# A new order of weight chunks: a gate block moves into the group of the memory values, and two blocks take turns later

## The chip, the cores and the metric

The kernel runs one program on all 8 cores of a Trainium2 chip, each core with its own TensorE (matmul), VectorE, ScalarE, GpSimd, SyncE and 16 DMA engines. The metric is the device time of the slowest core. Before the change the median of three runs is 293.28 us (292.97 to 293.64). Rows of the profile abbreviate: PE is TensorE, PEld its weight loads, DVE VectorE, ACT ScalarE, POOL GpSimd, SP SyncE, which issues most DMAs.

## The reference, cut to what matters

One decoder layer for 512 prompt positions and 8 sample rows. One projection of the normalised input `h` feeds three gated branches and three merge gates:

```python
h = rmsnorm(x, g_norm[l])
a_u, a_v, a_z, b_q, b_k, b_v, b_gd, b_z, c_q, c_z, gl = split_proj(h, w_in[l])
a_u, a_v = gelu(a_u), gelu(a_v)
vn = layernorm(a_v, ln_v_g[l], ln_v_b[l])           # the position norm
out_a = a_u * spatial_mix(vn, w_s, b_s) * silu(a_z)
out_b = gla_out(gla_chunked(...), gn_g, b_z)         # gated linear attention
mk, mv = mem_kv(mem, g_mem[l], w_mem_kv[l])          # memory keys and values
out_c = cross_attn(c_q, mk, mv) * silu(c_z)
gates = sigmoid(gl + b_gate)                         # three gates: A, B, C
x = x + sum(gates * einsum(branch outs, w_branch)) @ w_out
```

## The kernel before, in words

Each core computes 64 prompt rows and one sample row, in float32. All weights of the layer stream through every core. A block is one weight matrix: the projections K, Q, BZ, CQ, CZ, V, AZ, AU and AV, the gates GA, GB and GC, the memory keys MK and values MV, the branch projections PA, PB and PC, and OUT. A block is cut into chunks of 1 MB (1024 KB on the chip); most blocks have four, written here AU0 to AU3. A chunk is two units, so a block of four chunks has units 0 to 7.

`GROUPS` lists the blocks that take turns, chunk by chunk; from it come `CHUNKS` and `UNITS`, the one order that every engine follows. Chunk c lies in slot c mod 7 of `raw`. SyncE (`load`, L293 to L311) issues chunk c once chunk c-7 is used up: its last unit multiplied (`unit_done`), or, for the blocks in `PARTED` (K, MK, MV), its last unit split (`lo_done`); for the blocks in `ROW_SUMMED` also its last unit summed (`row_summed`). SyncE works in order, so one late slot holds back every later load.

Per unit TensorE runs `project` and then `hooks` (small matmuls and transposes). ScalarE and VectorE walk through the same units, each with hooks of its own. Ahead of its hooks, ScalarE makes the high part of the unit four places ahead if that is a split one (`hi`, L432), and VectorE the low part (`lo`, L1218), which TensorE needs for MK and MV. For a row-summed block VectorE multiplies each weight row by the sample's input and adds it up (`row_add`, L1245 for the first unit, L1248 for the others); TensorE joins the sums over partitions later (`row_joined`, a matmul at L706 from `ones`). Each engine is in order, so a hook that waits holds back everything behind it.

Three hooks matter here. At MV unit 3, ScalarE waits until TensorE has finished that unit and then reads the values out (L592). At unit 7 of a gate, ScalarE waits for the unit and applies the sigmoid (`rows_out`, L495). After PB unit 7, TensorE multiplies probabilities with memory values (`memory_values`), for which ScalarE copies the turned probabilities out (`pt_ready`, L506).

The position norm is a chain over three engines: AV's eight units end, ScalarE applies the gelu to the rows (L616) and to the joined sample row (`avs`, L606), VectorE takes statistics, ScalarE the root (L622), VectorE scales (L1509 to L1512) and forms `smp_var` (L1515 to L1517), which TensorE sums over partitions at GA unit 6 (L1158, after a first sum at GA unit 4, L1155).

The results of the projections lie in two pairs of PSUM banks. A block that takes over a pair waits until the block before it there has been read out (`pair_free`); AU is followed by GC in one pair, PB by GA in the other.

Of the kernel before, what the change touches and what calls it, by code (L numbers as in the profile page):

```python
# [62 lines left out]
BLOCKS = {"K": 2, "Q": 2}  # L63
for _name in ("BZ", "CQ", "CZ", "V", "GB", "MK", "MV", "PB", "AU", "AV", "AZ", "GC", "PC", "GA", "PA", "OUT"):
    BLOCKS[_name] = 4
GROUPS = [("K",), ("Q",), ("BZ",), ("CQ",), ("CZ",), ("V",), ("GB", "AZ", "MK"), ("MV", "AU", "PB"), ("AV", "GC"), ("GA",),
          ("PC",), ("PA",), ("OUT",)]
CHUNK = 2048
UNIT = CHUNK // 2
CHUNKS = [(name, c) for names in GROUPS for c in range(BLOCKS[names[0]]) for name in names]  # L70
UNITS = [(name, 2 * c + i) for name, c in CHUNKS for i in range(2)]
AT = {u: place for place, u in enumerate(UNITS)}
NCHUNKS, NUNITS = len(CHUNKS), len(UNITS)

# [6 lines left out]

ROW_SUMMED = ("CZ", "AZ", "AU", "AV", "GC", "PC")
ROW_UNITS = [place for place in range(NUNITS) if UNITS[place][0] in ROW_SUMMED]
JOINED = {("V", 1): "CZ", ("MK", 6): "AZ", ("PB", 7): "AU", ("GC", 7): "AV", ("GA", 0): "GC", ("PA", 4): "PC"}

GATES = {"GA": 0, "GB": 1, "GC": 2}
MERGED = ("PB", "PC", "PA")
# [20 lines left out]
def bass_rows_step(nc, weights, xt, xrows, xres, memt, prm_in, con_in, turn_in, wgd_in, up_in, bgate_in, gng_in, lng_in,  # L110
                   lnb_in, gf_in, wst_in, s0_in, kct_in, vc_in, y_out, st_out, mk_out, mv_out, ss_out, vn_out):
    with ExitStack() as ctx:
# [179 lines left out]
        def _(sp):  # L292
            def load(c):  # L293

                if c >= RAW_SLOTS:
# [5 lines left out]
                    if last in ROW_UNITS:  # L301
                        sp.wait_ge(row_summed, ROW_UNITS.index(last) + 1)
                name, j = CHUNKS[c]
                w = weights[name]
# [109 lines left out]
        def _(act):  # L414
# [93 lines left out]
            def hooks(name, n):  # L508
# [92 lines left out]
                if name == "AV" and n == 2:  # L601
                    act.wait_ge(sem("branch_turned"), 2)
                    turned_out(turned[:, 0, :], "branch_ready")
                if name == "GC" and n == 7:
                    act.wait_ge(rows_joined, ROW_SUMMED.index("AV") + 1)
                    A(avs, ps[:, AV_ROW, 0:QW], ACT.Gelu_apprx_tanh, scale=smp_r).then_inc(sem("avs_read"), 1)  # L606
                if name in GATES and n == 7:
# [5 lines left out]
                if name == "AV" and n == 7:  # L613
                    act.wait_ge(unit_done, AT["AV", 7] + 1)
                    for half in range(2):
                        A(av[:, half * HALF:(half + 1) * HALF], ps[:, 4 + half, :], ACT.Gelu_apprx_tanh,  # L616
                          scale=rr[:, R_AV:R_AV + 1]).then_inc(sem("av_read"), 1)
                if name == "GA" and n == 0:
                    sample_out("GC", sbz, ACT.Sigmoid)
                if name == "GA" and n == 1:  # L620
                    act.wait_ge(sem("ln_stats"), 1)
                    A(ln_inv, mean_var[:, 1:2], ACT.Sqrt, bias=eps).then_inc(sem("ln_root"), 1)  # L622
                if name == "GA" and n == 6:
# [5 lines left out]
                    rows_out("AZ", sz, ACT.Silu)  # L629
                if name == "MK" and n == 7:  # L630
                    sample_out("AZ", sz, ACT.Silu)
                if name == "AV" and n == 0:
                    sample_out("AU", gu, ACT.Gelu_apprx_tanh)
                if name == "PC" and n == 5:
                    act.wait_ge(sem("branch_turned"), 3)
# [42 lines left out]
        def _(pe):  # L678
# [491 lines left out]
            for name, n in UNITS:  # L1170
                if (name, n) == ("Q", 0):
                    pe.wait_ge(sem("xo_ready"), 8)
                if (name, n) == ("V", 0):
                    pe.wait_ge(sem("u_read"), KT)
                if (name, n) in (("PB", 0), ("PC", 0), ("PA", 0)):
                    pe.wait_ge(sem("branch_ready"), MERGED.index(name) + 1)
                if (name, n) == ("PA", 0):
                    for k in range(KT):
                        ins = last_branch(0, k)
                        if (name, k) in JOINED:  # L1180
                            row_joined(JOINED[name, k])
                    ins.then_inc(sem("pa_first"), 1)
                if name == "OUT":
                    continue
                project(name, n)
                if (name, n) in JOINED and name != "PA":
                    if name == "GC":
                        pe.wait_ge(sem("branch_ready"), 2)
                    row_joined(JOINED[name, n])
                hooks(name, n)  # L1190
# [11 lines left out]
        def _(dve):  # L1202
            V = nc.vector
# [196 lines left out]
            def hooks(name, n):  # L1400
# [87 lines left out]
                if name == "AV" and n == 0:  # L1488
                    dve.wait_ge(sem("wst_loaded"), 16)
                    V.tensor_tensor(wst[:, :, :], wst[:, :, :], mix_mask.unsqueeze(1).broadcast_to([P, AH, OWN]),  # L1490
                                    ALU.mult).then_inc(sem("wst_ready"), 1)
                if name == "GA" and n == 0:
                    for a in range(2):
                        dve.wait_ge(sem("av_read"), a + 1)
                        V.bn_stats(bn[:, a, :], av[:, a * HALF:(a + 1) * HALF]).then_inc(sem("bn_done"), 1)
                    dve.wait_ge(sem("bn_done"), 2)
                    V.bn_aggr(mean_var, bn).then_inc(sem("ln_stats"), 1)
                    dve.wait_ge(sem("avs_read"), 1)
                    link(V.bn_stats(bns[:, 0, :], avs))
                    V.bn_aggr(mean_var_s, bns).then_inc(sem("lns_stats"), 1)  # L1500
                if name == "GC" and n == 0:
# [1 line left out]
                    for block_name in ("AU", "AZ"):  # L1503
                        read_out(dve, block_name)
                    V.tensor_tensor(gu, gu, sz, ALU.mult).then_inc(sem("gates_ready"), 1)
                if name == "GA" and n == 1:
                    dve.wait_ge(sem("ln_root"), 1)
                    dve.wait_ge(sem("ln_loaded"), 32)
                    link(V.reciprocal(ln_inv, ln_inv))  # L1509
                    link(V.scalar_tensor_tensor(out=av, in0=av, scalar=mean_var[:, 0:1], in1=lng, op0=ALU.subtract, op1=ALU.mult))  # L1510
                if name == "GA" and n == 2:
                    V.scalar_tensor_tensor(out=av, in0=av, scalar=ln_inv, in1=lnb, op0=ALU.mult, op1=ALU.add).then_inc(sem("vn_ready"), 1)  # L1512
                if name == "GA" and n == 5:
                    dve.wait_ge(sem("smp_mean_summed"), 1)
# [216 lines left out]
```

## Time and profile before

| | |
|---|---|
| median of three runs | 293.28 us |
| profiled execution | 292.22 us, slowest core (core 5) 290.4 us from its first to its last instruction |
| cores 0 to 7 | 286.1, 288.4, 286.7, 289.7, 286.7, 290.4, 284.7, 290.2 us |
| TensorE busy | 274.6 us (95%) |
| VectorE busy | 158.8 us (55%) |
| ScalarE busy | 98.7 us (34%) |
| DMA | 84.26 MB, mean 290 GB/s |
| chain that ended last | TensorE 78%, VectorE 8%, DMA 8% |

The chain of waits follows the work that ended last back from the end; a share of it is time that would have to go for the kernel to end earlier. The timeline gives each instruction or run of equal ones with its start, its duration, and in brackets the idle time before it with what ended it. The ends of matmuls are modelled, so distances are taken from start to start.

### The profile page before, as it was taken

To read this page: it belongs to the slowest core of one execution; us is meant where nothing else is said; L and a number is where in the kernel's file an instruction comes from. 1 tells how busy PE (TensorE), PEld (TensorE's weight loads), DVE (VectorE), ACT (ScalarE), POOL (GpSimd) and SP (SyncE) were. 2 spreads that over 40 slices of the span, in tenths; PEclk is the share of its full clock that TensorE was granted. 3 is DMA by queue.
4 is the path that set the end of the run, shared out by engine and by line. 5 is a ranking of instruction groups with operands and counts; after the bars stand their busy time and mean duration, and the time that the engine had idled before them with its cause. 6 is when DMAs were issued, how large, how long until landed. Compare 5 with 4: busy or idle time off the path is not lost.

```text
span 290.4 us, 6441 instructions; the slowest of 8 cores (284.7 to 290.4 us)
## 1 busy us (share of the span) xinstructions
PE 274.6 (95%) x2835; PEld 166.4 (57%) x2835; DVE 158.8 (55%) x221; ACT 98.7 (34%) x158; POOL 37.8 (13%) x68
## 2 busy tenths in 40 slices
PE   8199999999989999999999999999999999997993
PEld 7199988434645456475774865565543334444451
DVE  0486802449553553667467642178079974694313
ACT  2568032787300028550534430460501043310122
POOL 0387003003200050102000000100043000000000
PEclk9869999999999999999999999999999999999998
DMA  5999999999999989997999997649999999999901
GB/s 144 292 343 305 291 325 326 209 354 329 340 326 309 313 291 316 331 322 230 311 308 329 314 364 263 239 135 295 329 340 273 346 341 340 329 330 316 341 29 37
DMA packets 20212, 84.26 MB, mean 290 GB/s; under 512 B 2333, under 2 KB 2341, under 8 KB 17624
## 3 DMA queue, kind: packets, MB, share of 16 engines
q1 hardware_dynamic: 17256, 73.57, 78.4%
q0 software_dynamic: 2848, 10.15, 11.8%
q8 instruction: 22, 0.36, 0.5%
q10 hardware_dynamic: 80, 0.13, 0.1%
q14 instruction: 6, 0.05, 0.1%
HBM read 82.72 MB, written 1.12 MB: 289 GB/s over the span
## 4 chain that ended last, share of the span: by engine, by line
PE 78%; DVE 8%; DMA 8%; ACT 3%; issue 2%; SPq 0%; DVEq 0%
PE ps L698 26%; PE ps L686 25%; PE ps L706 14%; PE ps L1045 6%; DMA raw<-in_w_OUT 4%; DMA ra<-in_xt 3%; DVE ra L1248 2%; DVE ra L1308 2%; PE ps L984 1%; PE ps L1030 1%; DVE ra L1327 1%; ACT ra L464 1%; PE ps L961 1%; ACT ra L472 1%; PE ps L1064 1%
## 5 line engine op out<-in xcount | busy, mean ns | idle before, releaser
L698 PE MATMUL ps<-raw,xo 128*32 128x512 f32 (+1 forms) x576 | 70.0, 572 | 0.0
L1218 DVE TENSOR_TENSOR w_lo<-raw,w_hi 128x1024 fp32r<-128x1024 f32 x20 | 24.7, 1241 | 30.2 <-ACT w_hi L432 30.2
L1248 DVE SCALAR_TENSOR_TENSOR ra<-raw,xs,ra 128x1024 f32<-128x1024 f32 x28 | 35.9, 1281 | 1.7
L698 PE MATMUL ps<-raw,turned 128*32 128x256 f32 (+1 forms) x384 | 31.9, 451 | 2.3 <-DMA raw<-in_w_PA 1.7
L706 PE MATMUL ps<-raw,xs 128*32 128x256 f32 (+1 forms) x384 | 28.7, 361 | 0.0
L698 PEld LDWEIGHTS ps<-raw,xo 128*32 128x32 f32 x576 | 16.8, 109 | 20.1 <-issue 14.8
L432 ACT ACTIVATE w_hi<-raw 128x1024 fp32r<-128x1024 f32 x20 | 20.5, 1057 | 20.5 <-DMA raw<-in_w_K 8.4
L686 PE MATMUL ps<-xg_lo,w_hi 128*128 128x258 f32 x64 | 19.4, 304 | 6.4 <-DVE xg_lo L1252 6.4
L706 PEld LDWEIGHTS ps<-raw,xs 128*32 128x32 f32 x384 | 13.0, 110 | 20.2 <-issue 18.6
L698 PEld LDWEIGHTS ps<-raw,turned 128*32 128x32 f32 x384 | 12.0, 110 | 15.6 <-issue 8.0
L1045 PE MATMUL ps<-ra 128*128 128x320 f32 x64 | 18.8, 442 | 0.8 <-DVE ra L1349 0.8
L686 PE MATMUL ps<-xg_hi,w_lo 128*128 128x258 f32 x64 | 19.3, 301 | 0.0
L686 PE MATMUL ps<-xg_hi,w_hi 128*128 128x258 f32 x64 | 19.2, 299 | 0.0
L686 PE MATMUL ps<-mem_lo,w_hi 128*128 128x256 f32 x64 | 18.7, 292 | 0.0
L686 PE MATMUL ps<-mem_hi,w_lo 128*128 128x256 f32 x64 | 18.1, 283 | 0.0
L686 PE MATMUL ps<-mem_hi,w_hi 128*128 128x256 f32 x64 | 18.1, 282 | 0.0
L1045 PEld LDWEIGHTS ps<-ra 128*128 128x128 f32 x64 | 11.7, 190 | 9.9 <-DVE mkv L1356 3.4
L686 PEld LDWEIGHTS ps<-xg_lo,w_hi 128*128 128x128 f32 x64 | 13.3, 208 | 6.6 <-issue 6.6
L706 PE MATMUL ps<-raw,xo 128*32 128x512 f32 x128 | 14.7, 593 | 0.0
L686 PEld LDWEIGHTS ps<-mem_lo,w_hi 128*128 128x128 f32 x64 | 12.2, 191 | 4.2 <-issue 3.3
L706 PE MATMUL ps<-raw,turned 128*32 128x256 f32 x192 | 13.7, 380 | 0.0
L686 PEld LDWEIGHTS ps<-xg_hi,w_lo 128*128 128x128 f32 x64 | 13.4, 209 | 0.0
(281 smaller groups left out, 430.6 us busy)
## 6 DMA issues: line engine op xcount, KB each, us to landing
raw<-in_w_BZ SPq DMA_DIRECT2D x4, 1024.0 KB, 35.2
raw<-in_w_CQ SPq DMA_DIRECT2D x4, 1024.0 KB, 14.9
raw<-in_w_CZ SPq DMA_DIRECT2D x4, 1024.0 KB, 14.7
raw<-in_w_V SPq DMA_DIRECT2D x4, 1024.0 KB, 23.3
raw<-in_w_GB SPq DMA_DIRECT2D x4, 1024.0 KB, 9.5
raw<-in_w_AZ SPq DMA_DIRECT2D x4, 1024.0 KB, 8.2
raw<-in_w_MK SPq DMA_DIRECT2D x4, 1024.0 KB, 7.7
raw<-in_w_MV SPq DMA_DIRECT2D x4, 1024.0 KB, 13.2
```

The lines of the kernel that those rows point to most:

```text
L432: A(w_hi[:, n % UNIT_SLOTS, :], src, ACT.Copy).then_inc(hi_done, 1)
L464: A(zb[:, h, 0:T], ps[:, 4 + h, :], ACT.Abs, bias=bg[:, h:h + 1]).then_inc(sem("z_abs"), 1)
L472: A(z, z, ACT.Exp, scale=-1.0).then_inc(sem("z_exp"), 1)
L686: ins = MM(out, left, right, start=start and n == 0, stop=stop and n == 2, skip_group_check=True)
L698: ins = MM(ps[r0:r0 + REP, b, cols], left[half][:, part * REP:(part + 1) * REP], right[half], start=start, stop=stop, skip_group_check=True)
L706: ins = MM(ps[q * REP:(q + 1) * REP, b, cols], left[q], right[q], start=start, stop=stop, skip_group_check=True)
L961: ins = TRP(ps[:, 6, i * P:(i + 1) * P], rows[:, i * P:(i + 1) * P], ident)
L984: ins = MM(ps[0:2 * RANK, 6 + s, 0:SPAN], wgd_parts[:, k, :], x[:, k, s * SPAN:(s + 1) * SPAN], start=(k == 0 and part == 0), stop=(k == K ...
L1045: ins = MM(ps[:, 4 + d % 4, 0:MIXED], xr[:, j, d * P:(d + 1) * P], at[:, j, :], start=(j == 0), stop=(j == NT - 1))
L1218: V.tensor_tensor(w_lo[:, n % UNIT_SLOTS, :], src, f32(w_hi[:, n % UNIT_SLOTS, :]), ALU.subtract).then_inc(lo_done, 1)
L1248: V.scalar_tensor_tensor(out=sums, in0=w, scalar=x, in1=sums, op0=ALU.mult, op1=ALU.add).then_inc(row_summed, 1)
L1308: link(V.tensor_tensor_scan(out=g[:, 0:T], data0=g[:, 0:T], data1=zb[:, h, 0:T], initial=0.0, op0=ALU.add, op1=ALU.subtract))
```

## The change

The table of groups is replaced by an order written out. AU and GC share the group of MV and PB, two chunks of them in each round; AV and GA take turns; the rest of GA follows. From chunk 32 on, by chunk:

```
chunk   before                       now
32-35   MV0 AU0 PB0 MV1              MV0 AU0 AU1 PB0
36-39   AU1 PB1 MV2 AU2              MV1 AU2 AU3 PB1
40-43   PB2 MV3 AU3 PB3              MV2 GC0 GC1 PB2
44-47   AV0 GC0 AV1 GC1              MV3 GC2 GC3 PB3
48-51   AV2 GC2 AV3 GC3              AV0 AV1 GA0 AV2
52-55   GA0 GA1 GA2 GA3              AV3 GA1 GA2 GA3
56-67   PC0 to PC3, PA0 to PA3, OUT0 to OUT3 in both
```

The number of chunks, matmuls and sums is the same. The hooks move with the order: the joins of the row sums (`JOINED`), the sample's part of AU and GC, the gelu of the sample row, and the position norm, whose statistics now stand at GA unit 2 instead of 0, with the steps behind them at units 3 and 4 instead of 1 and 2.

```diff
-GROUPS = [("K",), ("Q",), ("BZ",), ("CQ",), ("CZ",), ("V",), ("GB", "AZ", "MK"), ("MV", "AU", "PB"), ("AV", "GC"), ("GA",),
-          ("PC",), ("PA",), ("OUT",)]
+         + in_turn("GB", "AZ", "MK") + in_turn("MV", "AU", "AU", "PB", times=2) + in_turn("MV", "GC", "GC", "PB", times=2)
+         + in_turn("AV", "AV", "GA", times=2) + in_turn("GA", times=2) + in_turn("PC") + in_turn("PA") + in_turn("OUT"))
...
-JOINED = {("V", 1): "CZ", ("MK", 6): "AZ", ("PB", 7): "AU", ("GC", 7): "AV", ("GA", 0): "GC", ("PA", 4): "PC"}
+JOINED = {("V", 1): "CZ", ("MK", 6): "AZ", ("MV", 4): "AU", ("AV", 0): "GC", ("GA", 2): "AV", ("PA", 4): "PC"}
...
-                if name == "GC" and n == 7:
+                if name == "GA" and n == 2:
                     act.wait_ge(rows_joined, ROW_SUMMED.index("AV") + 1)
                     A(avs, ps[:, AV_ROW, 0:QW], ACT.Gelu_apprx_tanh, scale=smp_r).then_inc(sem("avs_read"), 1)
...
-                if name == "GA" and n == 0:
+                if name == "AV" and n == 1:
                     sample_out("GC", sbz, ACT.Sigmoid)
-                if name == "GA" and n == 1:
+                if name == "GA" and n == 3:
                     act.wait_ge(sem("ln_stats"), 1)
...
-                if name == "AV" and n == 0:
+                if name == "MV" and n == 5:
                     sample_out("AU", gu, ACT.Gelu_apprx_tanh)
...
-                if name == "GA" and n == 0:
+                if name == "GA" and n == 2:
                     for a in range(2):
                         dve.wait_ge(sem("av_read"), a + 1)
```

The first place is VectorE from the readout of the last memory keys into the group of MV. `ra<-raw,xs` rows are row sums, here of AU; `w_lo` rows are the low parts, the first two of them for MV units 2 and 3, the next two for MV units 4 and 5. Before:

```order
L1365 TENSOR_TENSOR mkv<-ps,cqt_pt 128x512 [waits unit_done]
L1245 TENSOR_SCALAR ra<-raw,xs 128x1024 [waits rows_joined,w_loaded5]
L1218 TENSOR_TENSOR w_lo<-raw,w_hi 128x1024 [waits hi_done]
L1248 SCALAR_TENSOR_TENSOR ra<-raw,xs,ra 128x1024 [waits row_summed,w_loaded5]
L1218 TENSOR_TENSOR w_lo<-raw,w_hi 128x1024 [waits hi_done]
L1248 SCALAR_TENSOR_TENSOR ra<-raw,xs,ra 128x1024 [waits row_summed,w_loaded1]
L1218 TENSOR_TENSOR w_lo<-raw,w_hi 128x1024 [waits hi_done]
L1248 SCALAR_TENSOR_TENSOR ra<-raw,xs,ra 128x1024 [waits row_summed,w_loaded1]
L1218 TENSOR_TENSOR w_lo<-raw,w_hi 128x1024 [waits hi_done]
```

Now, at the same place:

```order
L1373 TENSOR_TENSOR mkv<-ps,cqt_pt 128x512 [waits unit_done]
L1253 TENSOR_SCALAR ra<-raw,xs 128x1024 [waits rows_joined,w_loaded5]
L1256 SCALAR_TENSOR_TENSOR ra<-raw,xs,ra 128x1024 [waits row_summed,w_loaded5]
L1256 SCALAR_TENSOR_TENSOR ra<-raw,xs,ra 128x1024 [waits row_summed,w_loaded6]
L1226 TENSOR_TENSOR w_lo<-raw,w_hi 128x1024 [waits hi_done]
L1256 SCALAR_TENSOR_TENSOR ra<-raw,xs,ra 128x1024 [waits row_summed,w_loaded6]
L1226 TENSOR_TENSOR w_lo<-raw,w_hi 128x1024 [waits hi_done]
L1256 SCALAR_TENSOR_TENSOR ra<-raw,xs,ra 128x1024 [waits row_summed,w_loaded2] x2
L1256 SCALAR_TENSOR_TENSOR ra<-raw,xs,ra 128x1024 [waits row_summed,w_loaded3]
L1226 TENSOR_TENSOR w_lo<-raw,w_hi 128x1024 [waits hi_done]
L1256 SCALAR_TENSOR_TENSOR ra<-raw,xs,ra 128x1024 [waits row_summed,w_loaded3]
L1226 TENSOR_TENSOR w_lo<-raw,w_hi 128x1024 [waits hi_done]
```

Three row sums stood ahead of the third low part before; seven stand there now.

The second place is ScalarE from the readout of the second half of the memory values (L592, now L600) to the copy of the turned cross-attention rows. `sbz` is GC's gate, `cqt_pt` the copy of the turned probabilities, `ra` AU's rows. Before:

```order
L592 ACTIVATE mkv<-ps,small 128x512 [waits unit_done,rm_ready]
L592 ACTIVATE mkv<-ps,small 128x512
L495 ACT_TABLE_LOAD
L495 ACTIVATE ra<-ps,small 128x512 [waits unit_done]
L506 ACTIVATE cqt_pt<-ps 128x768 [waits p_turned]
L503 ACTIVATE ra<-ps,small 128x256 [waits rows_joined]
L506 ACTIVATE turned<-ps 128x768 [waits branch_turned]
```

Now:

```order
L600 ACTIVATE mkv<-ps,small 128x512 [waits unit_done,rm_ready]
L600 ACTIVATE mkv<-ps,small 128x512
L503 ACT_TABLE_LOAD [waits unit_done]
L503 ACTIVATE sbz<-ps,small 128x512 [waits outb_ready]
L514 ACTIVATE cqt_pt<-ps 128x768 [waits p_turned]
L511 ACTIVATE sbz<-ps,small 128x256 [waits rows_joined]
L514 ACTIVATE turned<-ps 128x768 [waits branch_turned]
```

Ahead of the copy of the probabilities there was AU's readout, with a table load that waits for nothing; now it is GC's, with a table load that waits for GC's last unit.

## Rows read from the trace of the kernel before

**Rows 1.** The view of the cores: span and mean granted clock.

```profile
core 7: 290.2 us, clock 0.985
```

**Rows 2.** Waits of TensorE, core 7, from 126 us on: total, times, longest.

```profile
PE ps L698 <- DMA raw<-in_w_PA: 1.4, 2, 0.7
...
PE ps L698 <- DMA raw<-in_w_OUT: 0.5, 1, 0.5
```

**Rows 3.** Timeline of TensorE, core 5: start, duration, instruction [idle before it, releaser].

```profile
263.08 0.64 PE L698 MATMUL ps<-raw,turned 128*32 128x256 f32 x8 [0.65 <-DMA raw<-in_w_PA]
...
266.53 0.64 PE L698 MATMUL ps<-raw,turned 128*32 128x256 f32 x8 [1.08 <-DMA raw<-in_w_PA]
...
273.22 1.93 PE L698 MATMUL ps<-raw,turned 128*32 128x256 f32 x32 [0.58 <-DMA raw<-in_w_OUT]
```

**Rows 4.** Windows: length, busy of PE, PEld, DVE, ACT, POOL; clock, DMA share, GB/s.

```profile
184.00:190.00 6.00, 6.00 (x56) 2.52 (x54) 1.96 (x2) 4.18 (x5) 1.09 (x2) 1.00 0.44 176
```

**Rows 5.** Timeline of SyncE: the issue of PB3, PA3 and OUT1.

```profile
190.54 0.37 SPq L311 DMA_DIRECT2D raw<-in_w_PB  x1
...
254.73 0.37 SPq L311 DMA_DIRECT2D raw<-in_w_PA  x1
...
260.29 0.34 SPq L307 DMA_DIRECT2D raw<-in_w_OUT  x1
```

**Rows 6.** DMA issues, PB3 and PB1 alone: size, us from issue to landing.

```profile
raw<-in_w_PB SPq DMA_DIRECT2D x1, 1024.0 KB, 6.5
...
raw<-in_w_PB SPq DMA_DIRECT2D x1, 1024.0 KB, 8.9
```

**Rows 7.** Timeline of VectorE in the group of MV.

```profile
188.04 1.23 DVE L1218 TENSOR_TENSOR w_lo<-raw,w_hi 128x1024 fp32r<-128x1024 f32 x1 [11.66 <-ACT w_hi L432]
```

**Rows 8.** Timeline of ScalarE at MV unit 3.

```profile
185.80 1.27 ACT L592 ACTIVATE mkv<-ps,small 128x512 f32<-128x512 f32 x2 [13.25 <-PE ps L686]
```

**Rows 9.** Timeline of TensorE: PB unit 0, MV unit 2, AU unit 4.

```profile
174.24 1.04 PE L698 MATMUL ps<-raw,turned 128*32 128x512 f32 x8
...
176.93 0.50 PE L686 MATMUL ps<-w_hi,mem_lo 128*128 128x512 f32 x1
...
185.63 1.92 PE L698 MATMUL ps<-raw,xo 128*32 128x512 f32 x16
```

**Rows 10.** The chain of waits: one GA unit, prompt rows and sample row.

```profile
239.08 0.86 PE ps L698 x8
239.94 0.43 PE ps L706 x8
```

**Rows 11.** Timeline of ScalarE at GA unit 7 and PC unit 5.

```profile
250.41 1.28 ACT L495 ACT_TABLE_LOAD   x1 [2.53 <-PE ps L706]
...
252.30 0.47 ACT L503 ACTIVATE gate<-ps,small 128x256 f32<-128x256 f32 x1
256.31 0.81 ACT L506 ACTIVATE turned<-ps 128x768 f32<-128x768 f32 x1 [3.55 <-PE ps L963]
```

**Rows 12.** Timeline of TensorE: AV's join, sums of the norm, the mixing.

```profile
236.75 0.61 PE L706 MATMUL ps<-ra,ones 128*32 128x256 f32 x8
...
244.17 0.38 PE L1155 MATMUL ps<-small,ones 128*128 128x1 f32 x2
...
247.20 0.38 PE L1158 MATMUL ps<-small,ones 128*128 128x1 f32 x2
...
250.12 1.06 PE L698 MATMUL ps<-ra,mkv 128*32 128x128 f32 x32
```

**Rows 13.** Timeline of ScalarE in the norm: the sample row's gelu, the root.

```profile
237.43 0.47 ACT L606 ACTIVATE ra<-ps,small 128x256 f32<-128x256 f32 x1 [2.17 <-PE ps L706]
...
241.58 0.29 ACT L622 ACTIVATE small<-small 128x1 f32<-128x1 f32 x1
```

**Rows 14.** Timeline of VectorE in the norm: the inverse root, `smp_var`.

```profile
241.91 0.17 DVE L1509 RECIPROCAL small<-small 128x1 f32<-128x1 f32 x1 [3.33 <-ACT small L622]
...
245.01 0.22 DVE L1517 SCALAR_TENSOR_TENSOR small<-small 128x1 f32<-128x1 f32 x1
```

More of the change, by code:

```diff
@@ L65, with in_turn @@
     BLOCKS[_name] = 4
-GROUPS = [("K",), ("Q",), ("BZ",), ("CQ",), ("CZ",), ("V",), ("GB", "AZ", "MK"), ("MV", "AU", "PB"), ("AV", "GC"), ("GA",),
-          ("PC",), ("PA",), ("OUT",)]
 CHUNK = 2048
 UNIT = CHUNK // 2
-CHUNKS = [(name, c) for names in GROUPS for c in range(BLOCKS[names[0]]) for name in names]
+def in_turn(*names, times=4):
+    return [name for _ in range(times) for name in names]
+ORDER = (in_turn("K", times=2) + in_turn("Q", times=2) + in_turn("BZ") + in_turn("CQ") + in_turn("CZ") + in_turn("V")
+         + in_turn("GB", "AZ", "MK") + in_turn("MV", "AU", "AU", "PB", times=2) + in_turn("MV", "GC", "GC", "PB", times=2)
+         + in_turn("AV", "AV", "GA", times=2) + in_turn("GA", times=2) + in_turn("PC") + in_turn("PA") + in_turn("OUT"))
+CHUNKS = [(name, ORDER[:place].count(name)) for place, name in enumerate(ORDER)]
 UNITS = [(name, 2 * c + i) for name, c in CHUNKS for i in range(2)]
@@ L80 @@
 RAW_SLOTS, UNIT_SLOTS, AHEAD = 7, 3, 4
-ROW_SUMMED = ("CZ", "AZ", "AU", "AV", "GC", "PC")
+ROW_SUMMED = ("CZ", "AZ", "AU", "GC", "AV", "PC")
 ROW_UNITS = [place for place in range(NUNITS) if UNITS[place][0] in ROW_SUMMED]
-JOINED = {("V", 1): "CZ", ("MK", 6): "AZ", ("PB", 7): "AU", ("GC", 7): "AV", ("GA", 0): "GC", ("PA", 4): "PC"}
+JOINED = {("V", 1): "CZ", ("MK", 6): "AZ", ("MV", 4): "AU", ("AV", 0): "GC", ("GA", 2): "AV", ("PA", 4): "PC"}
 GATES = {"GA": 0, "GB": 1, "GC": 2}
@@ L1186, in _ @@
                 if (name, n) in JOINED and name != "PA":
-                    if name == "GC":
+                    if name == "GA":
                         pe.wait_ge(sem("branch_ready"), 2)
@@ L1505, in hooks @@
                     V.tensor_tensor(gu, gu, sz, ALU.mult).then_inc(sem("gates_ready"), 1)
-                if name == "GA" and n == 1:
+                if name == "GA" and n == 3:
                     dve.wait_ge(sem("ln_root"), 1)
@@ L1510, in hooks @@
                     link(V.scalar_tensor_tensor(out=av, in0=av, scalar=mean_var[:, 0:1], in1=lng, op0=ALU.subtract, op1=ALU.mult))
-                if name == "GA" and n == 2:
+                if name == "GA" and n == 4:
                     V.scalar_tensor_tensor(out=av, in0=av, scalar=ln_inv, in1=lnb, op0=ALU.mult, op1=ALU.add).then_inc(sem("vn_ready"), 1)
```

## The prediction

> **What bounds the kernel now.** I read the view of the cores first: the slowest in the profiled execution are core 5 (290.4 us, the page's span) and core 7 (290.2 us) [rows 1]. Then I read TensorE's waits late in the program. From 126 us to nearly the end it works without a pause, then waits three times on core 5: 0.65 and 1.08 us for weights of PA and 0.58 us for OUT, 2.31 us together [rows 3]. On core 7 these are 1.4 + 0.5 = 1.9 us [rows 2]. So the kernel is bound by TensorE with a little DMA on top: whatever feeds it better can give back about 2 us and no more, since the change takes no matmul away.
>
> Next I asked why the weights are late there although the DMA engines were free earlier. In the window from 184 to 190 us they are busy for 0.44 of the time [rows 4], 3.4 us of loads that are never made up. The cause reads backwards over three engines. SyncE issues PB3 only at 190.54 [rows 5], since its slot held AU1, whose last row sum stands on VectorE behind a low part (`w_lo`) that waited 11.66 us for ScalarE [rows 7]. ScalarE had waited 13.25 us for TensorE to end MV unit 3 [rows 8]. A readout hook on ScalarE thus shuts a slot of AU, and SyncE with everything behind it. PB3 lands at 190.54 + 6.5 = 197.0 [rows 5, 6]; OUT1, 22 chunks later, at 273.2 [rows 3]: 76.2 / 22 = 3.46 us per chunk. The late start is carried to the end.
>
> **The change part by part.** *Slots in the group of MV.* ScalarE still waits at MV unit 3, but seven row sums of AU now stand ahead of the low part that hangs on it instead of three, and the slot behind the stall belongs to chunks that TensorE itself still has to use. TensorE's position decides. It ends AU units 0 and 1 at 174.24, where PB unit 0 starts before [rows 9]; that frees chunk 40's slot. AU units 2 and 3 add 2 x 0.86 us (a row-summed unit has only the prompt part of rows 10), so that MV unit 2 starts at 176.93 + 1.72 = 178.65 [rows 9], and by then chunks 40 to 43 are issued. The first lands at 174.24 + 6.5 = 180.7 and three more at 3.46 us each: chunk 43 lands at 191.1 instead of 197.0, 5.9 us earlier. MV units 2 and 3 with what lies between them take 185.63 - 176.93 = 8.70 us [rows 9]; AU units 4 and 5 end at 178.65 + 8.70 + 1.72 = 189.07, chunk 44 is issued there and lands at 195.6, so this pause costs the stream 195.6 - 191.1 - 3.46 = 1.0 us. Chunks have the same number in both orders from 56 on, so OUT1 would land at 191.1 + 1.0 + 22 x 3.46 = 268.2.
>
> *When it is needed.* Without its three waits TensorE would ask for PA3 at 266.53 - 0.65 - 1.08 = 264.80 and for OUT1 at 273.22 - 2.31 = 270.91 [rows 3]. The issue of both hangs on row sums of PC, which the change does not touch: 254.73 and 260.29 [rows 5]. They landed late because earlier loads stood in the queue. With a short queue a chunk takes 6.5 to 8.9 us [rows 6]: PA3 lands at 261.2 to 263.6, OUT1 at 266.8 to 269.2. Both are early by 1.2 us or more. So I take all of the 2.31 us (1.9 on core 7) as gone; the ends are 0 and 2.31.
>
> *The probabilities' copy.* `memory_values` needs `pt_ready` from ScalarE. Ahead of it now stands GC's gate, whose table load waits for GC's last unit; before, AU's load there waited for nothing. The same readout at GA shows the times: TensorE goes on at 250.12 [rows 12], the load starts 0.29 us later and what follows the 512-column sigmoid starts at 252.30, 2.18 us after TensorE went on; the copy takes 0.81 us [rows 11]: ready at 2.99. TensorE meanwhile has two units of PB, 2 x 1.29 = 2.58 us [rows 10]. It waits 0.4 us, with the restart about 0.5. Bounds: 0, if the load runs ahead of its unit, and 1.3, if the copy also slips by the length of the load [rows 11]. I take 0.5, since the rows show that load behind its unit.
>
> *The position norm.* AV now ends right ahead of GA unit 2. Count from there. TensorE: GA unit 2 (1.29), join (0.43), GA units 3 and 4 (2.58), and 0.11 to the first sum at L1155, as after GA unit 4 before; from it to L1158 3.03 us (247.20 - 244.17) [rows 10, 12]: 7.44. The chain: the join starts at 1.29, the sample row's gelu 0.68 later (237.43 - 236.75) and takes 0.47 [rows 12, 13]; table load 1.28 [rows 11]; root to inverse root 0.33, inverse root to the end of `smp_var` 245.01 + 0.22 - 241.91 = 3.32 [rows 13, 14]: 1.29 + 0.68 + 0.47 + 1.28 + 0.33 + 3.32 = 7.37. Before, `smp_var` ended 1.97 us ahead of L1158; now it is a tie. I charge 0.1 us for this; from here on each us that the chain slips is a us of TensorE. Bounds: 0 and, by one more table load, 1.2.
>
> *What costs nothing.* GC takes over AU's banks at its unit 0; AU's sample part is joined after MV unit 4 and read out while MV unit 5 runs. GA takes PB's banks after four units of AV. The low parts for MV unit 4: ScalarE is free at about 178.65 + 8.70 + 1.4 = 188.8, high and low part take 1.0 and 1.23 us, so 191.1, and TensorE arrives at 189.07 + 1.72 + 2.58 = 193.4; 2.3 us of cover. AV's row sums have GA's units between them, so VectorE is ahead of AV's last unit. GpSimd's loads for the end wait for `pv_done`, which comes later, but are first read after OUT.
>
> *The sum.* Core 5: 290.4 - 2.31 + 0.5 + 0.1 = 288.7. Core 7: 290.2 - 1.9 + 0.6 = 288.9, now the slowest. The slowest core falls by 1.5 us: 292.22 becomes 290.7 in the profiled execution. The median of the runs shown, 293.28, lies 1.06 above that execution; with the same step it becomes 291.8.
>
> **Rivals.** *The loads stay late (no change).* SyncE now waits for TensorE through each of three pairs of MV units and through AV's first units, four pauses, of which I priced the first at 1.0 us and the others at nothing. OUT1 at 268.2 has 2.7 us to spare, 3.3 with the new 0.6 us of waits. If the other three cost 1.5 to 1.9 us each, OUT1 lands 4.4 to 5.6 us later, TensorE waits 1.1 to 2.3 us for it and 0.6 elsewhere, against 2.31 before: within 0.6 us of the old time, 293.3. For it: the DMA engines are nearly full from 196 us on, so what is lost late can't be made up. Against it: when a pause starts, the other slots hold loads that are still on their way.
>
> *The queue runs dry (slower).* The same place, and it decides from 1.9 us a pause upwards. At 2.6 us each OUT1 lands 7.8 us later, at 276.0; TensorE waits 4.5 + 0.6 us against 2.31, 2.8 slower: 296.1. For it: a pause at a pair of MV units lasts 5 to 9 us, two chunks of the stream or more. Against it: the first pause, with the longest stretch of TensorE in it (8.70 us), comes to 1.0 us.
>
> *A switch of tables costs twice (slower).* If ScalarE stood still as long again at each load, the copy and the norm's root would each come 1.28 us later: waits of 1.8 and 1.2 us, 3.0 together. Core 7 ends at 290.2 - 1.9 + 3.0 = 291.3, 0.9 above the slowest before: 294.2. Against it: from the load's start at 250.41 to the second activation at 252.30 are 1.89 us [rows 11], of which 1.28 are the load; the 0.61 left is less than a first activation and such a stop would take. The Trainium skill (ScalarE: Activation LUTs, What ACT_TABLE_LOAD costs) puts a switch at about 1.28 us and a drain of about 1.38 us on top; the trace agrees with the first figure [rows 11] and shows no drain behind the load. By that page the sum would end about 1.1 us above the old time.
>
> **How the numbers follow.** Forecast 0.62, no change 0.20, dry queue 0.12, tables 0.03, others 0.03. This kernel's runs tell 0.2% (0.6 us) from no change. The forecast is faster by more than that; half of the others too: faster 0.64, same 0.20, slower 0.16. The forecast alone spans 290.4 (core 7's waits and the 1.06 us of the median all go, nothing new is paid) to 292.6. Up to 293.8 it takes in no change as well, with 0.15 left out above and little below.
>
> **What would show it.** Right: SyncE issues chunk 43 by about 179 and the DMA share between 184 and 190 rises; the waits for PA and OUT are gone; `memory_values` waits about 0.5 us for ScalarE; L1158 waits less than 0.3. Wrong: waits for weights of PA or OUT of 1 us or more, or any wait of TensorE over 1 us from AV to PC.

## The result, and the profile after

The changed kernel takes 290.37 us (median of 5), the kernel before 293.28 us: a ratio of 0.9904, 95% interval 0.9876 to 0.9931, or 2.8 us less by the ratio (2.0 to 3.6) and 2.9 by the medians. I had forecast 1.5 us less, 291.8 us. One of the five executions took 314.76 us, with two cores at a granted clock below 0.9; it is left out of the comparison, as such runs are everywhere below.

The view of the cores of the changed kernel (span, granted clock), for [rows 1]:

```profile
core 2: 288.6 us, clock 0.986
...
core 5: 286.9 us, clock 0.987
...
core 7: 285.3 us, clock 0.992
```

The slowest core is now core 2, and cores 5 and 7 are in the middle and the fastest. The list of TensorE's waits from 126 us on reads the same on every core (total, times, longest); it stands against [rows 2]:

```profile
PE ps L1205 <- ACT mkv L673: 0.8, 1, 0.8
PE ps L706 <- ACT cqt_pt L514: 0.3, 1, 0.3
```

The waits for PA and OUT are gone. The first line was there before too; the second is the new wait of `memory_values`. In TensorE's timeline of core 2 (start, duration, instruction, in brackets the idle time before it) the stretch of [rows 3] has no bracket any more. L706 and L714 of the changed kernel are L698 and L706 of the kernel before:

```profile
267.28 2.34 PE L706 MATMUL ps<-raw,turned 128*32 128x256 f32 x40
...
270.14 3.23 PE L706 MATMUL ps<-raw,turned 128*32 128x256 f32 x56
...
273.67 1.93 PE L714 MATMUL ps<-raw,turned 128*32 128x256 f32 x32
```

Chunk 43, which was PB3 before, is PB2 in the new order; the chunk behind it is MV3. SyncE issues the two at these times (start, duration; [rows 5]); the transfers follow in the view of DMA issues (size, us from issue to landing; [rows 6]):

```profile
179.60 0.49 SPq L319 DMA_DIRECT2D raw<-in_w_PB  x1
...
189.69 0.34 SPq L315 DMA_DIRECT2D raw<-in_w_MV  x1
```

```profile
raw<-in_w_PB SPq DMA_DIRECT2D x1, 1024.0 KB, 12.5
...
raw<-in_w_MV SPq DMA_DIRECT2D x1, 1024.0 KB, 7.3
```

And the windows of core 2 (length, busy time of PE, PEld, DVE, ACT, POOL, clock, DMA share, GB/s), the first one against [rows 4]:

```profile
184.00:190.00 6.00, 6.00 (x52) 3.20 (x48) 0.00 (x0) 2.12 (x4) 1.09 (x2) 1.00 0.98 339
190.00:196.00 6.00, 6.00 (x57) 2.98 (x48) 4.59 (x5) 5.50 (x10) 0.00 (x0) 1.00 0.90 246
```

Chunk 43 is issued 10.9 us earlier than before and lands at 192.1, not 197.0; the share from 184 to 190 us is 0.98, not 0.44. ScalarE and VectorE are stalled about as long as before, with no harm, since the row sums that SyncE needs there are done ahead of the stall (timelines of the two, core 2; [rows 7, 8]):

```profile
187.88 1.27 ACT L600 ACTIVATE mkv<-ps,small 128x512 f32<-128x512 f32 x2 [14.92 <-PE ps L694]
```

```profile
190.12 1.23 DVE L1226 TENSOR_TENSOR w_lo<-raw,w_hi 128x1024 fp32r<-128x1024 f32 x1 [10.54 <-ACT w_hi L440]
```

The page's chain that ended last, by engine, has more of TensorE than the 78% of before:

```profile
PE 85%; DMA 9%; ACT 2%; DVE 1%; issue 0%; SPq 0%; DVEq 0%; ACTq 0%
```

**The measure for the experiments.** The whole time also holds the start: in the profiled executions of the two kernels the cores begin their first large matmul anywhere between 11.2 and 13.9 us, and which core is late changes from one execution to the next. So I compare two stretches that TensorE's starts bound on every core: from the first matmul of the values (`w_hi,mem_lo`) to the mixing (`ra,mkv`), and from there to the last sums (`small,con`). On core 2 of the changed kernel:

```profile
166.24 0.40 PE L694 MATMUL ps<-w_hi,mem_lo 128*128 128x512 f32 x1
...
251.26 1.06 PE L706 MATMUL ps<-ra,mkv 128*32 128x128 f32 x32
...
282.89 0.41 PE L1205 MATMUL ps<-small,con 128*64 128x1 f32 x8
```

251.26 - 166.24 = 85.02 and 282.89 - 251.26 = 31.63 us. The same on all cores of the two kernels, worked out in this way:

```
                    values to mixing   mixing to last sums, cores 0 to 7
before              84.24 to 84.29     32.70 33.79 33.25 34.39 32.60 34.55 31.89 34.33
changed             84.97 to 85.02     31.62 to 31.63 on every core
```

The group itself became 0.73 us longer, the end 0.3 to 2.9 us shorter. Before, the cores 1, 3, 5 and 7 began their first large matmul last (12.1 to 13.9 us, the others 11.5 to 12.0) and also lost most at the end (2.2 to 2.9 us): in this execution a late start was paid for twice. In the changed kernel it is paid for once. Why the late cores lost more stays open: with block AU alone drawn together (experiment 3) core 3 began first, at 11.1 us, and lost 1.0 us, core 5 last, at 13.3 us, and lost 0.8.

### The profile page after: what moved, and what is told of

It reads as the page before. It is cut to its first block, busy times and chain, and to the rows that moved or that the text cites. A ratio compares the mean times of both kernels' runs of the same rounds, so it can differ in the third digit from the quotient of the medians.

```text
span 288.6 us, 6443 instructions; the slowest of 8 cores (285.3 to 288.6 us)
## 1 busy us (share of the span) xinstructions
PE 273.1 (95%) x2835; PEld 164.6 (57%) x2835; DVE 158.9 (55%) x221; ACT 101.7 (35%) x160; POOL 37.7 (13%) x68
## 3 DMA queue, kind: packets, MB, share of 16 engines
q0 software_dynamic: 2848, 10.15, 12.1%
## 4 chain that ended last, share of the span: by engine, by line
PE 85%; DMA 9%; ACT 2%; DVE 1%; issue 0%; SPq 0%; DVEq 0%; ACTq 0%
PE ps L706 32%; PE ps L694 25%; PE ps L714 15%; PE ps L1053 6%; DMA raw<-in_w_CQ 6%; DMA ra<-in_xt 4%; PE ps L992 1%; PE ps L1038 1%; PE ps L969 1%; PE ps L1072 1%; ACT L503 0%; DVE ra L1353 0%; PE ps L971 0%; PE ps L981 0%; PE ps L1019 0%
## 5 line engine op out<-in xcount | busy, mean ns | idle before, releaser
L706 PE MATMUL ps<-raw,xo 128*32 128x512 f32 (+1 forms) x576 | 69.3, 572 | 1.0 <-DMA raw<-in_w_CQ 1.0
L706 PE MATMUL ps<-raw,turned 128*32 128x256 f32 (+1 forms) x384 | 31.6, 451 | 0.0
L706 PEld LDWEIGHTS ps<-raw,xo 128*32 128x32 f32 x576 | 16.7, 109 | 22.3 <-issue 16.0
L714 PE MATMUL ps<-raw,xs 128*32 128x256 f32 (+1 forms) x384 | 28.6, 361 | 0.0
L714 PEld LDWEIGHTS ps<-raw,xs 128*32 128x32 f32 x384 | 13.0, 110 | 20.2 <-issue 18.6
L706 PEld LDWEIGHTS ps<-raw,turned 128*32 128x32 f32 x384 | 12.1, 110 | 12.2 <-issue 6.3
L714 PE MATMUL ps<-raw,xo 128*32 128x512 f32 x128 | 14.5, 593 | 0.0
L714 PE MATMUL ps<-raw,turned 128*32 128x256 f32 x192 | 13.7, 380 | 0.0
L694 PE MATMUL ps<-w_hi,mem_lo 128*128 128x512 f32 x32 | 13.3, 415 | 0.1
```

Of the source, the lines that this page charges most:

```text
L694: ins = MM(out, left, right, start=start and n == 0, stop=stop and n == 2, skip_group_check=True)
L706: ins = MM(ps[r0:r0 + REP, b, cols], left[half][:, part * REP:(part + 1) * REP], right[half], start=start, stop=stop, skip_group_check=True)
L714: ins = MM(ps[q * REP:(q + 1) * REP, b, cols], left[q], right[q], start=start, stop=stop, skip_group_check=True)
```

## The experiments

They ran on three chips, each set beside runs of the kernel before. Its median was 293.76 us on the first chip, 291.43 us on the second, and 310.2 us on the third, which granted TensorE a mean clock of about 0.9 in every execution. So sets are compared within a chip, and between the first two chips only by the stretches, where the clock was 1.00. The traces of the kernel before are from the set of the result and from the third chip; none was taken in the sets of the first and second.

**1. The group without the turns, and the turns without the group (first chip).**

```diff
# the group alone, against the changed kernel
-         + in_turn("AV", "AV", "GA", times=2) + in_turn("GA", times=2) + ...
+         + in_turn("AV") + in_turn("GA") + ...      # norm back at GA units 0 to 2
# the turns alone, against the changed kernel
-         ... in_turn("MV", "AU", "AU", "PB", times=2) + in_turn("MV", "GC", "GC", "PB", times=2)
+         ... in_turn("MV", "AU", "PB") + in_turn("GC")
```

> The change's first half alone: GC shares the group of MV, AU and PB as in the changed kernel, but AV's four chunks run first and GA's four behind them, with the norm at GA units 0 to 2. Measured by the stretch from the first matmul of MV to the first of the two last sums over partitions (before 116.2 to 118.8 us by core, changed 116.6 on all). Theory (the stall of the slots in the MV group makes the weights late): no wait for weights of PA or OUT, stretch 116.5 to 116.7 on every core, as fast as the changed kernel. Rival (the turns of AV and GA feed the end): waits for PA and OUT of 1 us or more come back on some cores, stretch 117.5 or more there.

Measured: 290.57 us, ratio 0.9894 (0.9862 to 0.9925); 84.96 to 85.00 and 31.62 to 31.63 us on every core.

> The change's second half alone: MV, AU and PB take turns as before, GC's four chunks follow, then AV and GA by turns as in the changed kernel, with the norm at GA units 2 to 4. Theory (the stall in the MV group): the load of PB3 is still issued behind ScalarE's wait at MV unit 3, about 25 us after MV's start, and TensorE waits 1.5 to 3 us for PA and OUT on the late cores; the stretch from MV to the last sums is 117.5 us or more on some cores. Rival (the turns feed the end): no such waits, 116.7 or less on all.

Measured: 294.3 us, ratio 1.0019 (0.9995 to 1.0042); mixing to the last sums 33.3 to 36.2 us. TensorE's waits and a window on core 0 of the turns alone:

```profile
PE ps L706 <- DMA raw<-in_w_PA: 1.8, 3, 0.9
...
PE ps L706 <- DMA raw<-in_w_OUT: 0.7, 1, 0.7
```

```profile
190.00:196.00 6.00, 6.00 (x46) 4.08 (x39) 4.42 (x6) 3.54 (x9) 0.00 (x0) 1.00 0.26 81
```

The whole gain is in the group of MV. The turns of AV and GA bring nothing, and alone they leave the pause in the loads (share 0.26) and the waits.

**2. The stall alone: ScalarE's readout moved (first chip).** My forecast named one cause, a hook of ScalarE that shuts a slot of AU. In the kernel before, this moves it away and leaves the order alone:

```diff
-                if name == "MV" and n % 4 == 3:
+                if name == "AU" and n % 4 == 3:
```

> The kernel before with one hook of ScalarE moved: it reads MV's values out at AU units 3 and 7 instead of MV units 3 and 7, so that the high part of MV unit 4 (and of 5 when it may) is made ahead of its wait for TensorE. No order of chunks changes. Theory (the stall alone): AU's row sums are done when TensorE needs the slot, PB3 is issued about 3.1 us earlier, at TensorE's AU unit 3 (21.5 us after MV's start instead of 24.7), PA3 and OUT1 land 3 us earlier, the waits of 2.9 us fall to 0.3 or less on every core, and nothing is paid in the group: stretch from MV to the last sums 115.9 to 116.3 us. As fast as the changed kernel or 0.5 us faster. Rival (it takes the new order, since TensorE frees AU's slots late): waits of 1.5 us or more stay, 117.5 or more on the late cores.

Measured: 292.77 us, ratio 0.9964 (0.9937 to 0.999). The hook's part went as expected on core 5: the low part waits 0.77 us instead of 11.66, PB3 is issued 21.75 us after the first matmul of the values instead of 24.7, and the share from 184 to 190 us rises from 0.44 to 0.64 (VectorE, SyncE, window):

```profile
177.63 1.23 DVE L1218 TENSOR_TENSOR w_lo<-raw,w_hi 128x1024 fp32r<-128x1024 f32 x1 [0.77 <-ACT w_hi L432]
```

```profile
188.08 0.37 SPq L311 DMA_DIRECT2D raw<-in_w_PB  x1
```

```profile
184.00:190.00 6.00, 6.00 (x52) 2.77 (x54) 0.38 (x2) 3.70 (x8) 1.09 (x2) 1.00 0.64 223
```

But the end missed my number: mixing to the last sums is 32.59 to 34.61 us, so 1.0 to 3.0 us of waiting stay where I expected 0.3 or less. TensorE's waits on core 5 (timeline):

```profile
271.73 1.93 PE L698 MATMUL ps<-raw,turned 128*32 128x256 f32 x32 [0.58 <-DMA raw<-in_w_OUT]
...
278.82 1.93 PE L706 MATMUL ps<-raw,turned 128*32 128x256 f32 x32 [1.20 <-DMA raw<-in_w_OUT]
```

The stall is a part of the cause and not the whole. Where the lead went is seen in the landings, counted from the first matmul of the values and worked out from each chunk's issue and its time to land:

```
chunk         before, core 5   readout moved, core 5   changed, core 2
43                31.2               27.8                  25.9
50                57.6               53.0                  51.0
51                62.3               60.7                  53.8
55  GA3           75.2               73.3                  71.7
60  PA0           91.0               89.1                  87.4
65  OUT1         107.3              105.3                 104.5
```

Up to chunk 50 the moved readout is 4.6 us ahead of the kernel before; one chunk later it is 1.6 us ahead. On the mean of the cores it is 2.5 us at chunk 50, 0.6 at chunk 51 and nothing at OUT1 (106.0 against 105.8). Its issue had not moved: 51.7 to 51.8 us after the first matmul of the values on every core, in both kernels. Chunk 51 is GC3 in the old order and its slot is that of AV0, which must be multiplied and summed first. In the new order the slot is that of MV3, which is free once its last unit is split: issued at 40.8. The pause does not vanish there, it moves: AV0's slot now belongs to chunk 55, issued at 61.1 instead of 63.0, and of the 6.5 us by which the changed kernel leads the moved readout at chunk 51, 2.6 are left at chunk 55 (means of the cores). SyncE's issue of chunk 51 with the readout moved (its transfer takes 9.0 us), and in the changed kernel (the first of the two; 13.0 us):

```profile
218.06 0.37 SPq L311 DMA_DIRECT2D raw<-in_w_GC  x1
```

```profile
207.02 8.13 SPq L319 DMA_DIRECT2D raw<-in_w_AV  x2
```

**3. Block AU alone drawn together (second chip), with the changed kernel again.** If GC's place gives the rest, an order with AU drawn together but GC beside AV mends the stall and keeps the late chunk 51:

```diff
-GROUPS = [..., ("MV", "AU", "PB"), ("AV", "GC"), ("GA",), ...]
+         ... in_turn("MV", "AU", "AU", "PB", times=2) + in_turn("MV", "PB", times=2)
+         + in_turn("AV", "GC") + in_turn("GA") + ...      # AU joined after MV unit 4
```

> Only Block AU is drawn together (MV AU AU PB twice, MV PB twice), GC stays with AV as before, the norm too; AU's join follows MV unit 4. Theory: the order gives back the lead in two places, the stall of the slots at MV unit 3 and the slot of AV0, on which GC3 (chunk 51) waits. Here the first is gone and the second stays: PB3 lands by 193, the DMA share from 184 to 190 us is above 0.8, but GC3 is issued only at about 217 to 218 and TensorE still waits 0.5 to 2 us for PA and OUT on the cores that start late; mixing to the last sums 32.6 to 34 us. Rival: the stall at MV unit 3 is the whole cause, as my forecast had it: then no wait for PA or OUT is left and mixing to the last sums is 31.6 us on every core.

> The changed kernel once more, beside the next kernel on the same chip. The time from the first matmul of MV unit 0 to the last sums should again be 116.6 us on every core, with one wait of TensorE of 0.8 us for the weights' product of L1205 and 0.3 us of idle time for the copy of the probabilities. If the 2.8 us that the whole time fell by are a property of the kernel, the ratio to the kernel before lies again within 0.988 to 0.993; if part of them came from which core happened to start late, the ratio moves toward the 2.2 us that the stretch of core 5 gained, 0.9925.

Measured: AU alone 290.66 us, ratio 0.998 (0.9957 to 1.0004); the changed kernel 289.56 us, ratio 0.9948 (0.9923 to 0.9974), its stretches 84.97 to 85.02 and 31.63 us as on the other chip. With AU alone, mixing to the last sums is 31.69 to 32.68 us. The ratio of the changed kernel lies above both values that I had named (0.988 to 0.993, or 0.9925), though its interval takes in 0.9925. Core 2, issue of PB3 and of GC3 by SyncE, the window, and the wait that is left:

```profile
177.28 0.48 SPq L319 DMA_DIRECT2D raw<-in_w_PB  x1
...
215.94 0.37 SPq L319 DMA_DIRECT2D raw<-in_w_GC  x1
```

```profile
184.00:190.00 6.00, 6.00 (x55) 2.39 (x57) 2.17 (x2) 4.40 (x5) 1.08 (x2) 1.00 0.79 274
```

```profile
275.38 1.93 PE L714 MATMUL ps<-raw,turned 128*32 128x256 f32 x32 [0.19 <-DMA raw<-in_w_OUT]
```

Both places count: PB3 is early (13.3 us after the first matmul of the values), GC3 is not, and 0.1 to 1.1 us of waiting stay at the end, in pieces of 0.2 to 0.4 us from start to start, most of them too short to be listed. That is mostly less than I expected (32.6 to 34 us), and more than the 31.6 us of the rival. Putting GC into the group removes these; that it does so through chunk 51's slot is read from the issue times, no run moved that slot alone. On this chip the changed kernel gains less, 1.5 us. That the weights came less late there before is inferred below, not seen.

The mean over all cores, which a late start of one core moves little, and the mean of the slowest core:

```
                      mean of cores       slowest core
first chip   before   289.49              291.96
             readout  288.84  (-0.65)     290.94  (-1.02)
             group    287.21  (-2.28)     288.84  (-3.12)
second chip  before   287.28              289.45
             AU       286.88  (-0.40)     288.77  (-0.68)
             changed  286.51  (-0.77)     287.83  (-1.62)
```

The moved readout pays nothing in the group, AU alone pays 0.25 us, the new group 0.73. With these added, the waiting removed is an estimate of 0.65 us against 3.0 on the first chip and 0.65 against 1.5 on the second. With the group or the changed kernel the slowest core gains about 0.85 us more than the mean on either chip. That fits late cores having waited most before; no trace of the kernel before in these two sets shows it.

**4. The two costs taken away (first and second chip).** The copy of the probabilities goes ahead of GC's sigmoid, and AU's join to a place where TensorE works in float32 anyway:

```diff
-("MV", 4): "AU"
+("PB", 3): "AU"
...
-                if name == "PB" and n == 7:
+                if name == "GC" and n == 5:
                     act.wait_ge(sem("p_turned"), 1)
                     turned_out(pt, "pt_ready")
```

> The changed kernel with two hooks moved: ScalarE copies the turned probabilities at GC unit 5, ahead of GC's sigmoid, and AU's row sums are joined after PB unit 3, ahead of MV unit 4 instead of between MV units 4 and 5. Theory: the 0.45 us of memory_values' wait and about 0.2 us of going from MV's matmuls to the join and back are gone; the part from MV's start to the mixing of positions takes 84.3 us instead of 85.0, the stretch to the last sums 115.9 to 116.0, 0.6 to 0.7 us faster than the changed kernel. Rival (both are hidden by something that ends later): the part stays at 84.8 to 85.0 us.

> The copy of the probabilities at GC unit 5 and AU's join behind PB unit 3, once more, beside the changed kernel on the same chip. Theory: the stretch from MV unit 0 to the last sums is 115.8 us on every core, 0.85 less than in the changed kernel, and the whole time is 0.5 to 1.0 us below that of the changed kernel in the same rounds. Rival: the start of the slowest core decides more than the stretch, and the two can't be told apart by their whole times, difference within 0.4 us.

Measured: on the first chip 290.44 us, ratio 0.989 (0.9851 to 0.9929); on the second 288.91 us, ratio 0.9924 (0.99 to 0.9948), 0.65 us below the changed kernel in the same set. The group takes 84.13 to 84.19 us on every core, 0.84 less than in the changed kernel and 0.1 less than before the change; the mean of the cores falls by 0.84 too (286.51 to 285.67). On the first chip the whole time is level with the group alone (290.57 us), though the mean of the cores is 0.6 us lower; I put that down to late starts (one core began the values at 167.6 us), which is not shown. The version with both hooks moved is the fastest here, by the second chip's 288.91 us.

How the cost is divided: AU alone has the join inside MV but no GC ahead of the copy, and its group takes 84.50 to 84.53 us, 0.25 more than before. The join is 0.43 us of matmuls in any place; the excess is its place between two units of MV, whose matmuls read split parts in another number format. TensorE's timeline in the changed kernel (core 2) shows it: from the last matmul of MV unit 4 to the second of MV unit 5 are 1.22 us, where two such steps take 0.45 in the version with the join moved (195.15 to 195.60 on core 2 of the first chip's run). Of the difference of 0.77, 0.43 are the join and 0.34 go at the two changes between MV's matmuls and the join's; whether the number format costs it or the other tile (128*32 against 128*128), no run separates:

```profile
196.49 0.39 PE L694 MATMUL ps<-w_hi,mem_hi 128*128 128x512 f32 x1
196.80 0.64 PE L714 MATMUL ps<-ra,ones 128*32 128x256 f32 x8
...
197.71 0.39 PE L694 MATMUL ps<-w_lo,mem_hi 128*128 128x512 f32 x1
```

In the changed kernel ScalarE's and TensorE's timelines show the copy (core 2):

```profile
217.84 1.28 ACT L503 ACT_TABLE_LOAD   x1 [4.26 <-PE ps L714]
219.13 0.69 ACT L503 ACTIVATE sbz<-ps,small 128x512 f32<-128x512 f32 x1
219.72 0.80 ACT L514 ACTIVATE cqt_pt<-ps 128x768 f32<-128x768 f32 x1
```

```profile
219.69 0.61 PE L714 MATMUL ps<-raw,turned 128*32 128x256 f32 x8
220.57 1.93 PE L706 MATMUL ps<-mkv,cqt_pt 128*32 128x256 f32 x32 [0.27 <-ACT cqt_pt L514]
```

From 219.69 to 220.57 are 0.88 us where eight such matmuls take 0.43: 0.45 us lost, of which the bracket shows 0.27. With 0.34 for the join this is 0.79 of the 0.84 that this version gives back; the order itself, without the two costs, is 0.1 us shorter than before. I also tried the copy's move alone, on the third chip.

> The changed kernel with the copy of the turned probabilities at ScalarE's GC unit 5 instead of PB unit 7; AU's join stays behind MV unit 4. Theory: the wait behind the table load is 0.45 us of the 0.73 that the stretch from MV unit 0 to the mixing got longer, the join inside MV the rest; 84.5 to 84.6 us. Rival: the wait only moves (the turned probabilities are not there yet, or GC's sigmoid takes the place of the wait): 84.9 to 85.0 us.

At that chip's clock (0.90 to 0.92 on the mean) the stretch came to 92.3 to 94.2 us, so the split by it failed. Only the wait can be read (ScalarE and TensorE, core 5): the copy runs right behind the readout, 4.7 us ahead of the table load, and TensorE goes on without a break, 0.44 us after the eight matmuls began.

```profile
222.79 0.81 ACT L514 ACTIVATE cqt_pt<-ps 128x768 f32<-128x768 f32 x1
227.46 1.28 ACT L503 ACT_TABLE_LOAD   x1 [3.86 <-PE ps L714]
```

```profile
229.31 0.61 PE L714 MATMUL ps<-raw,turned 128*32 128x256 f32 x8
229.75 1.91 PE L706 MATMUL ps<-mkv,cqt_pt 128*32 128x256 f32 x32
```

**5. One more table load in the norm (second chip).** The forecast called the norm's chain a tie with TensorE.

```diff
                 if name == "GA" and n == 3:
                     act.wait_ge(sem("ln_stats"), 1)
+                    A(scratch, eps, ACT.Sigmoid).then_inc(sem("table_ready"), 1)
                     A(ln_inv, mean_var[:, 1:2], ACT.Sqrt, bias=eps).then_inc(sem("ln_root"), 1)
```

> The changed kernel with one more small sigmoid (and so two more table loads) on ScalarE right ahead of the norm's root. Nothing else moves. Theory of the tie: the chain of the norm ends where TensorE asks for it, so that TensorE now waits 1.3 to 1.6 us at L1166 and MV unit 0 to the mixing is 86.3 to 86.5 us instead of 85.0. Rival: there is slack left in the chain, and the wait is under 0.5 us. A price of a switch as the Trainium skill has it (ScalarE: Activation LUTs, What ACT_TABLE_LOAD costs: 1.28 us and a drain of 1.38 us) would make two loads and two drains out of it, each load followed by an idle stretch of that length on ScalarE.

Measured: the group takes 86.48 to 86.53 us on every core, 1.5 us more; the whole time of the profiled execution is 291.98 us, that of the changed kernel's 289.09. It is one load more, not two, since the changed kernel had one at this place. TensorE's wait (L1167 is L1166 of the changed kernel) and ScalarE's timeline, core 2:

```profile
PE ps L1167 <- DVE small L1526: 1.5, 1, 1.5
```

```profile
240.04 1.28 ACT L630 ACT_TABLE_LOAD   x1
241.34 0.20 ACT L630 ACTIVATE small<-small 128x1 f32<-128x1 f32 x1
241.56 1.28 ACT L631 ACT_TABLE_LOAD   x1
242.85 0.29 ACT L631 ACTIVATE small<-small 128x1 f32<-128x1 f32 x1
```

241.56 - 240.04 = 1.52 us were added to the chain, and TensorE loses 1.5: no slack is left there, the tie is real.

**6. Kernel before, readout and AU alone on one chip (third chip).**

> The kernel before, profiled again on the chip of the next three. On the chip of the first experiments it took 293.8 us, on that of the second ones 291.4 us, while the changed kernel took 290.4 and 289.6. Theory: the two chips differ in how late the weights of PA and OUT come, and this is what the change removes; mixing to the last sums then lies above the 31.63 us of the changed kernel by 0.3 to 1.7 us on the average of the cores if this chip takes about 291.4 us, by 1.5 to 2.5 us if it takes about 293.5 us. Rival: all stages differ between chips; then MV unit 0 to the mixing is no longer 84.24 to 84.29 us.

> The kernel before with ScalarE's readout of the values' first and second half moved from MV units 3 and 7 to AU units 3 and 7, on the same chip as the kernel before and the next one. Theory, after the first run of it: the stall of the slots at MV unit 3 goes, but GC3 still waits for AV0's slot, so that mixing to the last sums falls by 0.3 to 1.0 us on the average of the cores and stays above 32.0. Rival: the stall is the whole cause, 31.63 on every core.

> Block AU drawn together and GC left with AV, on the same chip as the two kernels above. Theory: as with the readout moved, the second place stays: mixing to the last sums falls, against the kernel before on this chip, by half or more of what the changed kernel gains (31.63 us), but stays above 31.63 by 0.1 to 1.1 us. MV unit 0 to the mixing 84.5 us. If it is 31.63 on every core, GC's place costs nothing on this chip.

This was to settle, on one chip, how the gain divides between the two places, and did not: the chip ran all at a low granted clock. The kernel before took 310.2 us, the readout moved 309.96 and 310.32 us in the two executions that can be compared, AU alone 311.06 us, ratio 1.0028 (1.0001 to 1.0055). The values to the mixing take 92.1 to 94.3 us in the kernel before, as the rival of its expectation had it. The cores, TensorE's waits and a window on core 0 of the kernel before:

```profile
core 0: 303.9 us, clock 0.913
```

```profile
PE ps L1197 <- ACT mkv L665: 0.8, 1, 0.8
```

```profile
190.00:196.00 6.00, 6.00 (x56) 2.58 (x54) 1.86 (x2) 4.09 (x5) 1.09 (x2) 1.00 0.08 29
```

The pause is there as ever (a share of 0.08), but nothing waits for PA or OUT: TensorE, some 8 to 10 us slower from the values to the mixing, asks for them later. Mending the loads can give nothing back in that case, and AU alone gave nothing.

## Why the prediction was right, and where it was off

*The bound.* Right: TensorE with a little DMA on top. The waits of [rows 2, 3] went completely, on every core, and nothing else at the end took their place.

*Their size.* This term was mis-sized. I added up the idle times in the brackets, 2.31 us, but these count from modelled ends. From start to start [rows 3] say more: eight matmuls take 0.43 us, so 263.08 was due at 262.25, 266.53 at 265.27, 273.22 at 272.42, which is 0.83 + 1.26 + 0.80 = 2.89 us. Core 5's stretch bears that out: 34.55 - 31.63 = 2.92. So more than "about 2 us and no more" could be given back. The rows ahead of the three (kernel before, core 5):

```profile
261.82 0.61 PE L706 MATMUL ps<-raw,turned 128*32 128x256 f32 x8
...
264.84 0.61 PE L706 MATMUL ps<-raw,turned 128*32 128x256 f32 x8
...
271.13 1.50 PE L698 MATMUL ps<-raw,turned 128*32 128x256 f32 x24
```

*The cause.* Half right. ScalarE's stall shuts the slot, as told; but "the late start is carried to the end" does not hold. With the stall gone and the order kept, the lead is given back at chunk 51, and only 0.65 of 2.28 us of the mean come back (experiment 2). The second part of the change that I listed as free, GC in the group, does more than cost nothing: it gives chunk 51 an early slot, as far as the issue times show.

*The loads.* Chunk 43 issued by about 179 and landing at 191.1: measured 179.6 and 192.1. MV3 at 195.6: 197.0. OUT1 at 268.2: 270.7, on a core whose group starts 0.4 us later. There the sums, not the order of events, were off. Of the 2.1 us that OUT1 lands late, counted from the group's start, 0.6 are there at chunk 43 already, and 1.5 come behind it, where I had priced all pauses but the first at nothing. TensorE needs OUT1 24 matmuls after 270.14, by 271.4, so 0.7 us of the reserve was left, not 3. The rival of loads that stay late was nearer than its 0.20 suggests.

*The copy.* 0.5 predicted, 0.45 measured. *The norm.* 0.1 predicted as a tie; TensorE starts L1166 0.13 us after the last matmul of GA, instead of 0.11, and experiment 5 shows that there is no slack:

```profile
247.78 0.61 PE L714 MATMUL ps<-raw,xs 128*32 128x256 f32 x8
248.34 0.38 PE L1166 MATMUL ps<-small,ones 128*128 128x1 f32 x2
```

*What I called free.* AU's join after MV unit 4 was not: 0.34 us more than in its old place, of which the order gives 0.1 back.

*The sum.* On core 5's stretch the change gives 2.92 - 0.73 = 2.2 us where the forecast had 1.7. The whole time fell by 2.8, partly by luck: in the profiled executions the slowest core falls by 1.9 us (290.4 to 288.6) and the mean of the cores by 1.3, and on the second chip the same kernel gained 1.5. The forecast took the slowest core to stay one of two, and the median to follow one profiled execution. The 290.37 us are the lower end of the range, 290.4, to its one decimal. That end was itself mis-summed: 293.28 less 1.9 and 1.06 is 290.3.

*The tables.* The rival of a switch that costs twice fell. The Trainium skill (ScalarE: Activation LUTs, What ACT_TABLE_LOAD costs) adds a drain of about 1.38 us to a load of about 1.28 us. Experiment 5 has the load at 1.28 us, begun 0.02 us behind one activation and followed 0.01 us later by the next: the measurement decides, and no drain shows here.

## What to carry to other kernels

Where one engine issues all loads in order, look for every slot that comes free late, not only for the first: here a stall of an engine off the path and the slot of a block that must be multiplied and summed each gave the lead back, and mending one alone gave 0.65 of 2.28 us on one chip and 0.40 of 0.77 on another. Sum what TensorE loses from start to start, not by the idle times in brackets, and compare stretches bounded by the same instructions on every core when the start of the cores scatters by more than the change is worth. Ahead of a copy on which TensorE waits, put no activation that needs a new table.

## What the runs showed of the hardware that I had not expected

What the new order is worth differs from chip to chip: 1.9 us between the medians of 291.43 and 289.56 on one, 3.2 on another (293.76, and 290.57 for the group alone), for a cause that stays open. On a chip with a mean granted clock near 0.9 no wait for weights was left to remove. A float32 join of 0.43 us between two units of MV costs 0.34 us on top of its matmuls.
